# Feed-forward weights in 512-column chunks of half the contraction, gathered tokens times 512 columns, and all low parts of the experts on VectorE

## Chip, core and metric

The kernel is one program on one core of a Trainium2 chip. The metric is the device time in microseconds of one execution, from the runs of the program; lower is better.

## What is computed

Two layers of a decoder trunk, 256 tokens of width 1024, all in float32. Each layer has a mixer (one wide input projection, three causal token mixers, gates, an output projection) and a channel part: in layer 0 a dense SwiGLU of inner width 2816, in layer 1 eight SwiGLU experts of inner width 1408, of which each token takes two. Norms before and after each part are modulated by six vectors computed from a conditioning vector through `w_ada` (1024 x 6144 per layer).

```python
def swiglu(x, w_gate, w_up, w_down):
    return (jax.nn.silu(x @ w_gate) * (x @ w_up)) @ w_down
...
    for e in range(N_EXPERTS):
        out = out + combine[:, e:e + 1].astype(xf.dtype) * swiglu(xf, w_gate[e], w_up[e], w_down[e])
```

## The kernel before

**Products in three parts.** A float32 matrix is split in two: a high part, rounded to the format `fp32r` that TensorE multiplies at full pace, and a low part, the difference of the original and the high part. Each product is the sum of high x high, high x low and low x high (`mm3`). For weights ScalarE makes the high part by a copy (`high_part`, line 1226), and VectorE or GpSimd the low part by a subtraction (`lower_part`, line 566).

**Weights.** They stream from memory through `ring`, six slots of 1 MB (128 partitions x 2048 columns), loaded by SyncE in the order of the list `LOADS`, and in the experts of `ORDER`. A slot is loaded again when its last reader has signalled (`wait_used`). The high parts have three buffers, `wh`; a high part can be written when TensorE is done with the piece three before. The low parts have six, `wl`. In the dense layer VectorE makes the low parts of gate and GpSimd those of up and down. In the experts each piece is cut in two: GpSimd takes the first half of its columns, VectorE the second (`lower_by`).

**Feed-forward.** A unit is 1408 inner columns: the dense layer has two (`DENSE_UNITS`), each expert is one. A unit is walked in chunks of 256 inner columns, five of them and one of 128 (`F_CHUNKS`). A slot holds all 1024 rows of 256 columns of gate or up, or 256 rows of down. The order is gate and up of a chunk, then down of the chunk before (`ORDER`). The gate and up products of one 128-column tile share a PSUM bank, and tiles take turns in banks 0 to 2; down adds up in banks 4 to 7. ScalarE takes the sigmoid when gate and up of a chunk are both done; VectorE multiplies (lines 1729 and 1733, in `hidden`), ScalarE makes the high half `hidh`, VectorE the low half `hidl` (line 1741).

**The two ways of an expert.** Each engine reads how many tokens an expert has. Over 128: `unit("moe", e)` works on all 256 tokens, with weights as the stationary operand and 256 tokens moving. Else `few_tokens(e)`: a selection matrix gathers the tokens (`gather`, for expert e+1 during expert e, after chunk 2), VectorE scales and shifts them (line 1752), ScalarE and VectorE split them (`xgh`, `xgl`). They are the stationary operand, and 256 weight columns move; gate fills the first half of a bank, up the second. TensorE turns the hidden values before down, and the result is spread back over 256 rows by another product (`ygh`, `ygl`, `selT`). Four instructions of VectorE add it to the sum (line 1768).

**Modulation of layer 1.** It is computed beside the dense layer. `w_ada` comes in slots of 512 rows x 512 columns; VectorE sums eight row blocks, scaled by the condition, into 512 columns (lines 1523 and 1525), TensorE sums over the partitions (`ada_product`), and VectorE reads the result (`ada_read`, lines 1542 and 1548). There are twelve such sums, two for each two chunks.

All engines run their own list in order and wait on semaphores, so an instruction that waits holds up all behind it on its engine.

## Time and profile before

| | us |
|---|---|
| three runs, median | 1428.01 |
| lowest, highest | 1416.15, 1430.58 |
| the profiled execution | 1416.91 |
| its span (first to last instruction) | 1415.1 |

In the profile PE is TensorE, PEld its weight loads, DVE VectorE, ACT ScalarE, POOL GpSimd, SP SyncE. A group `ps<-wh,xgh` is a matmul into PSUM with `wh` moving and `xgh` stationary. PEclk is the clock granted to TensorE, 1.00 being 2.4 GHz and 0.50 being 1.2 GHz.

### The profile page before, as it was taken

The numbers are of one execution on the slowest core, as the hardware profiler recorded it, in microseconds if no ns is written. First come the engines' busy times: TensorE is split into PE (matmuls) and PEld (weight loads), VectorE is DVE, ScalarE is ACT, GpSimd is POOL, SyncE is SP. The second block draws the span as 40 slices with busy tenths as digits, with TensorE's granted clock in tenths as the row PEclk, the third lists the DMA queues.
The fourth block names the chain that finished last, engine by engine and source line by source line (L and its number), as shares of the span: only waits on it lengthen the run. The fifth ranks groups of instructions, "written<-read, shape, count | busy, mean of one in ns | idle before, by whom it ended". The sixth has DMA issues, their size and how long they took to land.

```text
span 1415.1 us, 20885 instructions
## 1 busy us (share of the span) xinstructions
PE 1205.4 (85%) x8054; PEld 1082.3 (76%) x8055; DVE 978.0 (69%) x1306; ACT 647.3 (46%) x721; POOL 737.9 (52%) x226
## 2 busy tenths in 40 slices
PE   5786888886998996797989669999798989899995
PEld 2676787766987984796977568899687888778784
DVE  2888756358977896547225539663596988988896
ACT  1423454334333333345651516543456575756663
POOL 0435533133453466285331408665386887878783
PEclk9878988997998998898999759999899999999998
DMA  9786445344978787253231508764578787878781
GB/s 310 221 265 206 152 150 178 134 157 148 308 245 289 251 264 236 90 179 119 91 103 60 178 13 274 239 205 151 176 249 264 249 300 254 296 247 268 245 272 74
DMA packets 228054, 286.96 MB, mean 203 GB/s; under 512 B 9972, under 2 KB 196492, under 8 KB 227852
## 3 DMA queue, kind: packets, MB, share of 16 engines
q1 hardware_dynamic: 227676, 284.83, 61.4%
q8 instruction: 57, 0.93, 0.3%
q0 software_dynamic: 304, 1.05, 0.3%
q14 instruction: 17, 0.14, 0.0%
HBM read 284.82 MB, written 1.05 MB: 202 GB/s over the span
## 4 chain that ended last, share of the span: by engine, by line
PE 42%; DVE 34%; issue 11%; DMA 6%; ACT 6%; SPq 1%; DVEq 0%; ACTq 0%
PE ps L734 41%; DVE wl L566 12%; DVE acc L1506 5%; ACT wh L1226 2%; DMA ring<-in_w_ada 2%; DMA ring<-in_w_up_dense 2%; DVE acc L1525 2%; DVE big L1752 1%; DVE hidl L1741 1%; DVE xn L1585 1%; DVE big L1729 1%; DVE acc L1523 1%; DVE top L1584 1%; DVE big L1644 1%; DVE big L1658 1%
## 5 line engine op out<-in xcount | busy, mean ns | idle before, releaser
L566 POOL TENSOR_TENSOR wl<-ring,wh 128x1024 fp32r<-128x1024 f32 (+2 forms) x216 | 732.0, 3400 | 656.5 <-ACT wh L1226 654.1
L1226 ACT ACTIVATE wh<-ring 128x2048 fp32r<-128x2048 f32 (+1 forms) x228 | 407.8, 1789 | 349.5 <-PE ps L734 139.0
L566 DVE TENSOR_TENSOR wl<-ring,wh 128x1024 fp32r<-128x1024 f32 (+2 forms) x156 | 326.2, 2106 | 73.3 <-ACT wh L1226 70.8
L734 PE MATMUL ps<-hTh,wh 128*128 128x256 f32 x976 | 278.5, 285 | 1.7 <-DVE hTl L1493 1.7
L734 PE MATMUL ps<-hTl,wh 128*128 128x256 f32 x976 | 274.5, 281 | 0.0
L734 PE MATMUL ps<-hTh,wl 128*128 128x256 f32 x976 | 274.4, 281 | 0.0
L734 PE MATMUL ps<-wh,xgh 128*128 128x256 f32 (+1 forms) x672 | 196.0, 292 | 6.0 <-issue 5.7
L734 PE MATMUL ps<-wh,xgl 128*128 128x256 f32 (+1 forms) x672 | 191.2, 284 | 0.0
L734 PE MATMUL ps<-wl,xgh 128*128 128x256 f32 (+1 forms) x672 | 191.1, 284 | 0.0
L734 PEld LDWEIGHTS ps<-hTh,wh 128*128 128x128 f32 x976 | 186.7, 191 | 5.7 <-issue 5.2
L734 PEld LDWEIGHTS ps<-hTl,wh 128*128 128x128 f32 x976 | 186.8, 191 | 0.2
L734 PEld LDWEIGHTS ps<-hTh,wl 128*128 128x128 f32 x976 | 186.7, 191 | 0.0
L734 PE MATMUL ps<-wh,hidh 128*128 128x512 f32 x286 | 116.8, 408 | 30.8 <-DVE hidl L1741 29.2
L734 PEld LDWEIGHTS ps<-wh,xgh 128*128 128x128 f32 x672 | 130.8, 195 | 15.1 <-issue 7.3
L734 PEld LDWEIGHTS ps<-wl,xgh 128*128 128x128 f32 x672 | 131.0, 195 | 0.3
L734 PEld LDWEIGHTS ps<-wh,xgl 128*128 128x128 f32 x672 | 130.6, 194 | 0.3 <-issue 0.3
L734 PE MATMUL ps<-wl,hidh 128*128 128x512 f32 x286 | 112.9, 395 | 0.0
L734 PE MATMUL ps<-wh,hidl 128*128 128x512 f32 x286 | 112.7, 394 | 0.0
L1506 DVE SCALAR_TENSOR_TENSOR acc<-ring,cond,acc 128x256 f32<-128x256 f32 x133 | 103.9, 781 | 4.8
L734 PE MATMUL ps<-wh,hTh 128*128 128x256 f32 (+2 forms) x256 | 84.8, 331 | 17.4 <-DVE hTl L1493 9.3
L734 PEld LDWEIGHTS ps<-wh,hidh 128*128 128x128 f32 x286 | 54.3, 190 | 49.5 <-DVE wl L566 18.1
L734 PE MATMUL ps<-wl,hTh 128*128 128x256 f32 (+2 forms) x256 | 83.6, 327 | 0.0
(232 smaller groups left out, 1785.6 us busy)
## 6 DMA issues: line engine op xcount, KB each, us to landing
ring<-in_w_ada SPq DMA_DIRECT2D x48, 1024.0 KB, 7.6
ring<-in_w_gate_moe SPq DMA_DIRECT2D x40, 1024.0 KB, 5.4
ring<-in_w_up_moe SPq DMA_DIRECT2D x40, 1024.0 KB, 5.4
ring<-in_w_down_moe SPq DMA_DIRECT2D x40, 1024.0 KB, 5.0
ring<-in_w_in SPq DMA_DIRECT2D x38, 1024.0 KB, 5.3
ring<-in_w_gate_dense SPq DMA_DIRECT2D x10, 1024.0 KB, 10.5
ring<-in_w_up_dense SPq DMA_DIRECT2D x10, 1024.0 KB, 8.2
ring<-in_w_down_dense SPq DMA_DIRECT2D x10, 1024.0 KB, 5.1
```

What stands on the lines that cost most here:

```text
L566: eng.tensor_tensor(low_of(key)[:, a:b], ring[:, slot(key), a:b], high_of(key)[:, a:b].bitcast(F32), ALU.subtract)\
L734: return pe.matmul(o, a, b, start=start, stop=stop, **kw)
L1226: act.activation(high_of(key), ring[:, slot(key), 0:width(key)], ACT.Copy).then_inc(high, 1)
L1506: i = dve.scalar_tensor_tensor(out=o, in0=w[:, k, :], scalar=cond[:, k:k + 1], in1=o, op0=ALU.mult, op1=ALU.add)
L1523: s = dve.tensor_scalar(o, w[:, i, :], cond[:, k:k + 1], None, ALU.mult)
L1525: s = dve.scalar_tensor_tensor(out=o, in0=w[:, i, :], scalar=cond[:, k:k + 1], in1=o, op0=ALU.mult, op1=ALU.add)
L1584: link(dve.max(top8[:, :], s))
L1585: link(dve.match_replace(s, top8[:, :], s, TAKEN))
L1644: link(dve.tensor_tensor(gate(0, m), gate(0, m), gate(1, m), ALU.add))
L1658: i = dve.tensor_tensor(resid[:, t, c], src, gtg[:, g, c], ALU.mult)
L1729: last = dve.tensor_tensor(gsig[:, c], g, sig[:, c], ALU.mult)
L1741: dve.tensor_tensor(hidl[:, ch % 2, 0:n], src, hidh[:, ch % 2, 0:n].bitcast(F32), ALU.subtract).then_inc(hid_low, 1)
```

## The change

**Chunks and slots.** Chunks are 512 columns wide: two of 512 and one of 384. A slot of gate or up holds 512 rows x 512 columns (half of the contraction, h = 0 or 1), so a chunk has two pieces of each kind, and `ORDER` has 18 entries: pieces 0 to 3 are gate and up of chunk 0, 4 to 7 of chunk 1, 8 and 9 down of chunk 0, 10 to 13 gate and up of chunk 2, 14 and 15 down of chunk 1, 16 and 17 down of chunk 2. Pieces have 2048 columns, those of the last chunk's gate and up 1536, piece 17 has 1024. The number of pieces per unit is 18 as before.

```diff
     NADA = 6 * D // 256
-    F_CHUNKS = [(256 * j, min(256, FE - 256 * j)) for j in range((FE + 255) // 256)]
-    FT = FE // P
-    UNIT = 3 * len(F_CHUNKS)
+    KH = KD // 2
+    F_CHUNKS = [(512 * j, min(512, FE - 512 * j)) for j in range((FE + 511) // 512)]
+    NCH = len(F_CHUNKS)
+    UNIT = 6 * NCH
     assert UNIT % NS == 0
...
-    ORDER = [("gate", 0), ("up", 0)]
-    for ch in range(1, NCH):
-        ORDER += [("gate", ch), ("up", ch), ("down", ch - 1)]
-    ORDER.append(("down", NCH - 1))
+    ORDER = []
+    for ch in range(NCH):
+        ORDER += [("gate", ch, 0), ("gate", ch, 1), ("up", ch, 0), ("up", ch, 1)]
+        if ch > 0:
+            ORDER += [("down", ch - 1, 0), ("down", ch - 1, 1)]
+    ORDER += [("down", NCH - 1, 0), ("down", NCH - 1, 1)]
+    PLACE = {entry: i for i, entry in enumerate(ORDER)}
+
...
+    def down_rows(ch, h):
+
+        return (0, 2) if h == 0 else (2, F_CHUNKS[ch][1] // P - 2)
+
+    PAIRS = [(0, 1), (4, 5), (2, 3), (6, 7), (10, 11), (8, 9)]
+    STEPS = DENSE_UNITS * NCH
+
+    def rows_step(n):
+
+        return 2 * PAIRS[n][0] // 4 in (2, 5)
...
         s = []
         for u in range(DENSE_UNITS):
-            for i, (kind, ch) in enumerate(ORDER):
-                s.append((kind, u, ch))
-                if i + 1 < len(ORDER) and ORDER[i + 1][0] == "gate" or i + 1 == len(ORDER):
-                    n = u * NCH + ch + (1 if kind == "down" and i + 1 < len(ORDER) else 0)
-                    s += [("ada", 1, 2 * n), ("ada", 1, 2 * n + 1)]
+            for kind, ch, h in ORDER:
+                s.append((kind, u, ch, h))
+                if kind != "down" and h == 1:
+                    i = 0 if kind == "gate" else 1
...
     def lower_by(key):
 
         if key[1] == "moe":
-            return {"gpsimd": (0, 4), "vector": (4, KD)}
+            return {"vector": (0, KD)}
         return {"vector" if key[0] == "gate" else "gpsimd": (0, KD)}
...
+            def half_columns(s, matrix, h, c0, w):
+
+                return sp.dma_start(place(s, w, KH), matrix[KH * P * h:KH * P * (h + 1), c0:c0 + w].rearrange("(k p) n -> p k n", p=P))
...
+                if key == ("in", 1, 6):
+                    wait_full(sp, "down", DENSE_UNITS - 1, 3)
+                    sp.dma_start(bands[:, :], consts[:, FIRST:]).then_inc(small_loaded, 16)
```

**Units on all tokens.** Gate fills banks 0 and 1, up banks 2 and 3. The sigmoid is taken when gate is done, no longer after up. VectorE's gated product and hidden product are one instruction each (`gate_product`, `hidden`).

```diff
+                def project(kind, ch):
...
-                        wait_split(pe, (kind, name, ch), e)
-                        wt = pair_tile((kind, name, ch), w)
-                        for r in range(w // P):
-                            f = 2 * ch + r
-                            if half == 0 and not (name == 0 and ch == 0):
-                                pe.wait_ge(hid_done, count(un, NCH, ch - 1 + r))
-                            for k in range(KD):
+                    nr = w // P
+                    if not (name == 0 and ch == 0):
+                        pe.wait_ge(hid_done if half else gate_prod, count(un, NCH, ch))
+                    if half:
+                        before_up(ch)
+                    for h in range(2):
+                        if h == 1 and not half and name != "moe" and name * NCH + ch > 0:
+                            summed_before(ch)
+                        wait_split(pe, (kind, name, ch, h), e)
+                        wt = pair_tile((kind, name, ch, h), w, KH)
+                        for r in range(nr):
+                            o = ps[:, 2 * half + r // 2, (r % 2) * T:(r % 2 + 1) * T]
+                            for kk in range(KH):
+                                k = KH * h + kk
                                 if name == 0 and ch == 0 and half == 0 and r == 0:
                                     wait_h(0, 1, k)
-                                last = mm3(ps[:, f % 3, half * T:(half + 1) * T], [x[:, k, r * P:(r + 1) * P] for x in wt],
-                                           tokens(k, slice(0, T)), k == 0, k == KD - 1)
+                                last = mm3(o, [x[:, kk, r * P:(r + 1) * P] for x in wt], tokens(k, slice(0, T)),
+                                           r % 2 == 0 and k == 0, k == KD - 1 and (r % 2 == 1 or r == nr - 1), skip_group_check=True)
                         last.then_inc(up_used if half else gate_used, 1)
```

**Few tokens.** Gathered tokens stay the stationary operand and 512 (or 384) weight columns move; gate has bank 0, up bank 1. Gathering comes after chunk 1. The last down products are in one piece, first half then second half of the output.

```diff
+                    w, b = F_CHUNKS[ch][1], int(kind == "up")
+                    pe.wait_ge(hid_done if b else gate_prod, count(un, NCH, ch))
+                    for h in range(2):
+                        wait_split(pe, (kind, "moe", ch, h), e)
+                        wt = pair_tile((kind, "moe", ch, h), w, KH)
+                        for kk in range(KH):
+                            k = KH * h + kk
+                            last = mm3(ps[:, b, 0:w], (xgh[:, k, :], xgl[:, k, :]), [x[:, kk, :] for x in wt], k == 0, k == KD - 1)
+                        last.then_inc(up_used if b else gate_used, 1)
...
 
                 for ch in range(NCH):
-                    pe.wait_ge(hid_done, count(un, NCH, ch - 1))
                     products("gate", ch)
                     if ch > 0:
                         turn_hidden(ch - 1)
                     products("up", ch)
                     if ch > 0:
-                        down(ch - 1)
+                        down(ch - 1, 0)
+                        if ch == NCH - 1:
+                            turn_hidden(ch)
+                        down(ch - 1, 1)
                     if ch == GATHER_AT:
                         for b in (4, 5):
                             pe.wait_ge(free[b], e + MOE_FIRST[b])
                         gather(e + 1, 4)
```

**Experts' low parts and scaling.** GpSimd has no work in the expert loop: VectorE makes all low parts, at the places written out in its list. ScalarE scales and shifts the gathered tokens.

```diff
+            def gathered_raw(e, b0):
+
+                act.wait_ge(gathered, e + 1)
+                for k in range(KD):
+                    last = act.activation(xraw[:, k * P:(k + 1) * P], ps[:, b0 + k // 4, (k % 4) * P:(k % 4 + 1) * P], ACT.Identity,
+                                          scale=modc[:, 1, 3, k:k + 1], bias=modc[:, 1, 2, k:k + 1])
+                    if k % 4 == 3:
+                        last.then_inc(xraw_ready, 1)
...
+                    if (kind, h) == ("gate", 1):
+                        act.wait_ge(gate_used, count(un, 2 * NCH, 2 * ch + 2))
                         if few:
-                            last = act.activation(sig[:, 0:w], ps[:, ch % 2, 0:w], ACT.Sigmoid)
+                            last = act.activation(sig[:, 0:w], ps[:, 0, 0:w], ACT.Sigmoid)
                         else:
-                            for r in range(w // P):
-                                last = act.activation(sig[:, r * T:(r + 1) * T], ps[:, (2 * ch + r) % 3, 0:T], ACT.Sigmoid)
+                            n = w // P * T
+                            last = act.activation(sig[:, 0:n], ps[:, 0:2, :].rearrange("p a b -> p (a b)")[:, 0:n], ACT.Sigmoid)
...
+                    if few and (kind, ch, h) == ("gate", GATHER_AT + 1, 0):
+                        gathered_raw(e + 1, 4)
+                    if few and (kind, ch, h) == ("up", NCH - 1, 1):
                         gathered_high(e + 1)
                     if few and i == UNIT - 1:
                         for half, b in enumerate((3, 7)):
                             act.wait_ge(few_sum, 2 * e + half + 1)
                             act.activation(ygh[:, half * 512:(half + 1) * 512], ps[:, b, :], ACT.Copy).then_inc(few_high, 1)
...
+            def gate_product(un, ch, few=False):
 
...
-                for g, _, c in tiles:
-                    last = dve.tensor_tensor(gsig[:, c], g, sig[:, c], ALU.mult)
-                last.then_inc(gate_prod, 1)
+                    n = w // P * T
+                    o, a, b = gsig[:, 0:n], ps[:, 0:2, :].rearrange("p a b -> p (a b)")[:, 0:n], sig[:, 0:n]
+                dve.tensor_tensor(o, a, b, ALU.mult).then_inc(gate_prod, 1)
+
+            def hidden(un, ch, few=False):
+
+                w = F_CHUNKS[ch][1]
                 dve.wait_ge(gate_prod, count(un, NCH, ch + 1))
-                for _, u, c in tiles:
-                    last = dve.tensor_tensor(hid[:, c], u, gsig[:, c], ALU.mult)
-                last.then_inc(hid_done, 1)
+                dve.wait_ge(up_used, count(un, 2 * NCH, 2 * ch + 2))
+                if few:
+                    o, a, b = hid[:, 0:w], ps[:, 1, 0:w], gsig[:, 0:w]
+                else:
+                    n = w // P * T
+                    o, a, b = hid[:, 0:n], ps[:, 2:4, :].rearrange("p a b -> p (a b)")[:, 0:n], gsig[:, 0:n]
+                dve.tensor_tensor(o, a, b, ALU.mult).then_inc(hid_done, 1)
...
+            def low_moe(i, e):
+
+                kind, ch, h = ORDER[i]
+                lower_part(dve, "vector", (kind, "moe", ch, h), e)
+
+            def low_next(e, *entries):
 
                 with dve.If(e < E - 1):
-                    lower_part(dve, "vector", (kind, "moe", 0), e + 1)
...
-                            for a in ada_of_step(n)[0:1]:
-                                ada_sum_pair(a)
-                            if ch < NCH - 1:
-                                lower_part(dve, "vector", ("gate", u, ch + 1))
+                            if n > 0:
+                                pairs_read(n - 1)
+                            pair_sum(n, 0)
+                            gate_product((u, 0), ch)
+                            pair_sum(n, 1)
                             hidden((u, 0), ch)
-                            for a in ada_of_step(n - 1)[0:1]:
-                                ada_read(1, a)
+                            if n + 1 < STEPS:
+                                lower_part(dve, "vector", ("gate", (n + 1) // NCH, (n + 1) % NCH, 0))
                             hidden_low((u, 0), ch)
-                        if u < DENSE_UNITS - 1:
-                            lower_part(dve, "vector", ("gate", u + 1, 0))
+                            if n + 1 < STEPS:
+                                lower_part(dve, "vector", ("gate", (n + 1) // NCH, (n + 1) % NCH, 1))
                         for b in range(4):
                             wait_full(dve, "down", u, b)
                             add_unit(b, u)
-                    ada_read(1, ada_of_step(DENSE_UNITS * NCH - 1)[0])
...
+                            gate_product(un, 0, few=True)
+                            low_moe(4, e)
+                            low_moe(5, e)
+                            hidden(un, 0, few=True)
+                            low_moe(6, e)
+                            low_moe(7, e)
+                            gate_product(un, 1, few=True)
+                            low_moe(8, e)
+                            hidden_low(un, 0, few=True)
+                            low_moe(9, e)
+                            hidden(un, 1, few=True)
+                            low_moe(10, e)
+                            low_moe(11, e)
+                            low_moe(12, e)
+                            low_moe(13, e)
+                            gate_product(un, 2, few=True)
+                            low_moe(14, e)
+                            hidden_low(un, 1, few=True)
+                            low_moe(15, e)
+                            hidden(un, 2, few=True)
+                            low_moe(16, e)
                             gathered_low(e + 1)
+                            hidden_low(un, 2, few=True)
+                            low_moe(17, e)
+                            low_next(e, 0)
                             for half, b in enumerate((3, 7)):
                                 dve.wait_ge(few_high, 2 * e + half + 1)
```

**Modulation.** There are six steps, one for each wide chunk, each with two 512-column sums (`pair_sum`), read at the next step (`pairs_read`). TensorE's products for them stand between the halves of gate. The **pooling bands** have their own tensor, whose place the wider hidden buffers share in the feed-forward parts; it is loaded again (1 MB) after piece 6 of the second mixer's input projection.

How VectorE's list moves in the first chunk of the dense layer (`acc` is the modulation sum, `big` from `ps` the gated and the hidden product, `wl` a low part, `hidl` the hidden low half). VectorE there before:

```order
231 L1523 TENSOR_SCALAR acc<-ring,cond 128x512
232 L1525 SCALAR_TENSOR_TENSOR acc<-ring,cond,acc 128x512 x7
233 L566 TENSOR_TENSOR wl<-ring,wh 128x2048
234 L1729 TENSOR_TENSOR big<-ps,big 128x256 x2
235 L1733 TENSOR_TENSOR big<-ps,big 128x256 x2
236 L1741 TENSOR_TENSOR hidl<-big,hidh 128x512
```

VectorE in the same chunk after the change:

```order
231 L1626 TENSOR_SCALAR acc<-ring,cond 128x512
232 L1628 SCALAR_TENSOR_TENSOR acc<-ring,cond,acc 128x512 x7
233 L1857 TENSOR_TENSOR big<-ps,big 128x1024
234 L1626 TENSOR_SCALAR acc<-ring,cond 128x512
235 L1628 SCALAR_TENSOR_TENSOR acc<-ring,cond,acc 128x512 x7
236 L1869 TENSOR_TENSOR big<-ps,big 128x1024
237 L574 TENSOR_TENSOR wl<-ring,wh 128x2048
238 L1876 TENSOR_TENSOR hidl<-big,hidh 128x1024
239 L574 TENSOR_TENSOR wl<-ring,wh 128x2048
```

The low part of the next gate stood before the gated product and stands behind the hidden product; a second modulation sum stands between the two products.

VectorE at the end of an expert with few tokens (`xgl` is the split of the next expert's gathered tokens). Before:

```order
651 L566 TENSOR_TENSOR wl<-ring,wh 128x1024
652 L1741 TENSOR_TENSOR hidl<-ps,hidh 128x256
653 L1723 REGISTER_ALU
654 L1729 TENSOR_TENSOR big<-ps,big 128x128
655 L1733 TENSOR_TENSOR big<-ps,big 128x128
656 L565 REGISTER_ALU
657 L566 TENSOR_TENSOR wl<-ring,wh 128x512
658 L1745 COMPARE_AND_BRANCH
659 L565 ISA
660 L566 TENSOR_TENSOR wl<-ring,wh 128x1024
661 L1745 UNCONDITIONAL_BRANCH
662 L1741 TENSOR_TENSOR hidl<-ps,hidh 128x128
```

VectorE at the same place after the change:

```order
602 L574 TENSOR_TENSOR wl<-ring,wh 128x2048
603 L1863 REGISTER_ALU
604 L1869 TENSOR_TENSOR big<-ps,big 128x384
605 L573 REGISTER_ALU
606 L574 TENSOR_TENSOR wl<-ring,wh 128x2048
607 L1891 ISA
608 L1893 TENSOR_TENSOR xgl<-big,xgh 128x512
609 L1891 REGISTER_ALU
610 L1893 TENSOR_TENSOR xgl<-big,xgh 128x512
611 L1876 TENSOR_TENSOR hidl<-ps,hidh 128x384
612 L573 REGISTER_ALU
613 L574 TENSOR_TENSOR wl<-ring,wh 128x1024
```

A full piece stands behind the hidden product, and the split of the gathered tokens now stands ahead of the hidden low half and the last piece.

## Rows read from the trace of the kernel before

**Rows 1.** The page, its head and the busy shares of its part 1
```profile
span 1415.1 us, 20885 instructions
PE 1205.4 (85%) x8054; PEld 1082.3 (76%) x8055; DVE 978.0 (69%) x1306; ACT 647.3 (46%) x721; POOL 737.9 (52%) x226
```

**Rows 2.** Windows by stage; columns: window, us, busy us of each engine, PEclk, DMA share, GB/s
```profile
333.00:558.50 225.50, 208.98 (x1416) 190.23 (x1416) 183.91 (x187) 81.28 (x77) 112.54 (x26) 0.95 0.77 255
909.60:1012.00 102.40, 93.26 (x670) 87.04 (x669) 51.23 (x62) 42.13 (x42) 52.51 (x19) 0.97 0.56 176
1149.30:1213.10 63.80, 58.81 (x410) 53.08 (x409) 57.20 (x55) 40.10 (x38) 50.94 (x19) 1.00 0.83 270
1213.10:1278.15 65.05, 60.13 (x410) 54.21 (x409) 58.03 (x57) 40.09 (x37) 50.96 (x19) 0.97 0.81 267
1278.15:1343.40 65.25, 60.31 (x412) 54.34 (x411) 55.45 (x54) 40.12 (x38) 51.88 (x19) 0.97 0.81 265
```

**Rows 3.** Groups of one few-token expert, 1149.3 to 1213.1 us (busy, mean ns | idle before)
```profile
L566 DVE TENSOR_TENSOR wl<-ring,wh 128x1024 fp32r<-128x1024 f32 x15 | 36.7, 2465 | 2.7 <-ACT wh L1226 2.5
...
L566 DVE TENSOR_TENSOR wl<-ring,wh 128x512 fp32r<-128x512 f32 x3 | 3.3, 1095 | 0.0
...
L1768 DVE SCALAR_TENSOR_TENSOR big<-ps,comb,big 128x512 f32<-128x512 f32 x4 | 2.7, 743 | 0.0
L1752 DVE TENSOR_SCALAR big<-ps,modc 128x128 f32<-128x128 f32 x8 | 2.6, 396 | 0.0
```

**Rows 4.** Timeline of TensorE in three stretches; columns: start us, us, instruction
```profile
1156.08 0.28 PE L734 MATMUL ps<-wh,xgh 128*128 128x256 f32 x1
1156.20 0.28 PE L734 MATMUL ps<-wl,xgh 128*128 128x256 f32 x1
...
1160.00 0.39 PE L734 MATMUL ps<-wh,hidh 128*128 128x512 f32 x1
...
1160.45 0.39 PE L734 MATMUL ps<-wh,hidl 128*128 128x512 f32 x1
...
1195.16 0.27 PE L734 MATMUL ps<-wh,xgh 128*128 128x128 f32 x1
1195.27 0.28 PE L734 MATMUL ps<-wl,xgh 128*128 128x128 f32 x1
```

**Rows 5.** Waits of the same expert: us in total, times, longest
```profile
...
PEld ps L734 <- DVE wl L566: 3.8, 7, 1.1
PE ps L734 <- DVE hidl L1741: 2.9, 4, 0.8
DVE wl L566 <- ACT wh L1226: 2.5, 2, 2.1
PE ps L734 <- DVE ygl L1941: 1.8, 1, 1.8
```

**Rows 6.** Groups over the whole span, shapes kept apart
```profile
...
L1226 ACT ACTIVATE wh<-ring 128x2048 fp32r<-128x2048 f32 x196 | 374.6, 1912 | 322.8 <-PE ps L734 127.5 <-DMA ring<-in_w_gate_dense 67.5 <-DMA ring<-in_w_in 63.6
L1525 DVE SCALAR_TENSOR_TENSOR acc<-ring,cond,acc 128x512 f32<-128x512 f32 x84 | 65.2, 776 | 4.0 <-DMA ring<-in_w_ada 1.0
L566 DVE TENSOR_TENSOR wl<-ring,wh 128x2048 fp32r<-128x2048 f32 x10 | 22.9, 2288 | 16.0 <-ACT wh L1226 16.0
L1640 DVE TENSOR_TENSOR big<-ps,big 128x512 f32<-128x512 f32 x24 | 16.6, 690 | 41.3 <-PE ps L734 40.9
```

**Rows 7.** Dense layer: timeline of VectorE, of GpSimd, then waits in 333.0 to 558.5 us
```profile
349.01 4.69 DVE L1741 TENSOR_TENSOR hidl<-big,hidh 128x512 fp32r<-128x512 f32 x1 [0.78 <-ACT hidh L1277]
...
348.54 4.61 POOL L566 TENSOR_TENSOR wl<-ring,wh 128x2048 fp32r<-128x2048 f32 x1 [0.44 <-ACT wh L1226]
...
PE ps L734 <- DVE hidl L1741: 8.8, 2, 6.0
PE ps L734 <- DVE gtg L1542: 3.9, 1, 3.9
PE ps L734 <- DVE modc L1548: 3.7, 4, 1.9
```

471 lines of the change are left out of this document (262 added, 209 removed).

## The prediction

> **What bounds the kernel now.** I read the page's head first [rows 1]: TensorE is busy 85% of the span, so it is the first suspect, but a share over the span hides stages. Next the windows, cut by stage [rows 2]. The dense layer is 225.5 us with TensorE busy 209.0. The expert with over 128 tokens takes 102.4 us, TensorE busy 93.3. An expert with few tokens takes 63.8 to 65.3 us, TensorE busy 58.8 to 60.3, VectorE 55.5 to 58.0, GpSimd 51; the DMA share is 0.81 to 0.83 there. Cut at the turned selection that opens each pass of the expert loop, only one of the eight passes is the long kind (670 matmuls against 410), so seven experts take the few-token way. Four resources are close together in it, and TensorE leads.
>
> Third, what TensorE's time is made of. The durations of single matmuls overlap, so I read the distance from one start to the next [rows 4]: 0.12 us with 256 columns, 0.11 with 128, and 0.45 for two with 512, so 0.225. A column costs 0.44 ns at 512, 0.47 at 256, 0.86 at 128: narrow products pay for the loading of their stationary half. Fourth, the waits of the same expert [rows 5]: TensorE waits in the queue of its weight loads 3.8 us for low halves from VectorE, 2.9 for the low half of the hidden values, 1.8 for the split result. It is idle for 5.0 us of 63.8 in all [rows 2].
>
> **Products of the few-token experts.** Before: 5 chunks of 256 and one of 128, gate and up, 8 blocks of the contraction, 3 products: 240 x 0.12 + 48 x 0.11 = 34.1 us. After: 96 products of 512 at 0.225 (the spacing that the down products show) = 21.6 us, and 48 of 384. No row shows 384 columns: between 0.12 (as 256) and 0.225 (as 512) they cost 5.8 to 10.8 us; I take the middle, 0.172, 8.3 us. Sum 29.9, so **4.2 us less per expert** (1.7 to 6.7). Down (66 products, 15 us), gathering (32 at 0.11, 3.5 us) and the rest (some 3.5 us) stay. TensorE's own work goes from 56.3 to 52 us. Before, the expert lasted 64.7 (mean of three [rows 2]), so about 8 us are waits and joints.
>
> The page "TensorE: Matmul & The Clock Gate" of the Trainium skill (section Back-to-back issue gap) gives N/2.4 + 2.5 ns for an isolated product: 216 ns at 512, near the 225 here. By it 384 columns would take 162.5 ns, an estimate that would put the sum some 0.5 us per expert lower.
>
> **VectorE takes over the low parts.** GpSimd's half goes. An expert has 33,792 columns of weights: 13 pieces of 2048, four of 1536 and one of 1024. One 2048-column piece on VectorE is 2.29 us [rows 6]; by columns 1536 is 1.72, 1024 about 1.2: together 37.9 us. Before, VectorE spent 36.7 + 3.3 us on half of that work [rows 3], since a 1024-column piece took 2.47 on average, twice the 1.15 that half of 2.29 would be. So VectorE does twice the work in two us less. Removed from it: scaling the gathered tokens, 2.6 us, now ScalarE's. What stays is 57.2 - 36.7 - 3.3 - 2.6 = 14.6 us at most. So VectorE comes to at most 52.5 us, and less by what was blocking: about 49.
>
> Why were they so long? In the dense layer a 512-column subtraction of VectorE took 4.69 us beside a GpSimd subtraction of 4.61 that began 0.5 us before it [rows 7]: it stood until GpSimd was done. "SBUF — State Buffer" in the Trainium skill (The single rule, and its bullets) says that an instruction with two SBUF inputs and a GpSimd one exclude each other for a whole instruction; the trace agrees, 4.69 against 4.61. That rule speaks for the expert part and against the dense part, where GpSimd keeps its work.
>
> **Where TensorE will wait in such an expert.** Three buffers hold high parts, so a piece goes: TensorE done with the piece three before, ScalarE 1.91 us, VectorE 2.29 us [rows 6]. TensorE takes 2.7 us per half chunk, so it needs a piece 5.4 us after that release; 4.2 plus semaphores just fits, and the line 4.2 + 2.7 over three buffers is 2.3 us per piece, below 2.7. Misses come where a queue has something else in between. (a) At the start of an expert four additions (2.7 us [rows 3]), the selection and piece 2 stand ahead of piece 3: about 1.3 us. (b) In the last chunk ScalarE scales the gathered tokens (2.6 us, by VectorE's row) between a piece and the sigmoid, and the half chunk is shorter (2.1 us): about 3 us before the down products. (c) Piece 17 stands behind the split of the gathered tokens and of the hidden values: about 2 us before the last down products. (d) the split result, about 1 us as now (1.8 [rows 5]). That is 7.3 us, against 8 before; from nothing waited (0) to 10. **Gain per expert 4.5 us, 31.5 for seven.** DMA: same bytes in about 60 us, a share of about 0.88 (0.82 x 64.7 / 60), with rows of 2 KB in place of 1 KB; I count nothing for it.
>
> **The large expert.** Same products (256 columns moving, 0.12 apart), gate and up banks apart. Low pieces come through one queue but TensorE takes 5.6 us per half chunk. Nothing, give or take 2.
>
> **Dense layer.** The number of products, of low parts and of modulation sums is unchanged; the order is not (rows of VectorE shown with the change). Before, the low part of the next gate stood ahead of the gated product. Now it stands behind the hidden product, which waits for the up weights to be used. Where down products follow, these 11 us (48 x 0.23) cover it. They do not after the first chunk of either unit, where gate(1) comes right after up(0): there TensorE waits for a 1024-column product (0.69 per 512 columns [rows 6], so 1.3 us), then 2.3 us of low part, 3.9 us with the signals; in the second unit the two modulation sums (sixteen steps of 0.78 [rows 6] and what blocks them) end some 2.5 us late, so 6.5. At the end of unit 0 the low half of the hidden values stands behind the low part of the next unit's gate, whose high part waits for the down weights: 1.9 + 2.3 + 0.8 + signals, 5.5 us. Sum 16; GpSimd in the way of one of them (up to 4.7 each) adds 5. So 21 us (10 to 30), against 16.4 that the present order waits in this stage [rows 7], which go: 8.8 for the hidden values' low half, 3.9 and 3.7 for modulation read late. **Plus 4** (-6 to +14).
>
> **The rest.** The pooling bands are loaded a second time (1 MB) in mixer 1, six slots ahead of their reader; at 48 products x 0.12 = 5.8 us a slot the reload has room. Nothing.
>
> **Sum.** 1416.9 (profiled execution, span 1415.1 [rows 1]) - 31.5 + 4 = 1389 us. The profiled execution lies 11 us under the median of the runs shown (1428.0); carried to it the sum is 1400. I take 1394, between.
>
> **Rivals.**
> *Waits vanish* (nothing late in VectorE's line): experts at 55 us, seven times 9.7 less, 68, dense equal: about 1350. For it: the line of 2.3 us per piece lies under 2.7. Against: the shared queues of (a) to (c).
> *The gain is taken back* (no change): TensorE is sooner ready than the pieces. If ScalarE, VectorE or DMA set the pace, 64.7 stays 63: seven times 1.7 less, dense +8: about 1413 on the profiled base, 1418 by the middle I use. For it: VectorE 49 to 52 and DMA 0.88 of 60 are both near TensorE's 52.
> *VectorE's single queue becomes the bound* (slower): every one of 18 pieces costs it, beside its work, a wait at the head for its high part, while the hidden products behind it wait too. At 49 + 18 x 1.0 = 67 us an expert the seven lose 16, dense +10: 1443 on the profiled base, about 1448 by the middle. It decides from about 0.9 us a piece. For it: GpSimd no longer runs beside, so every late high part now holds up the one queue. Against: VectorE waited only 2.5 us for high parts in 63.8 [rows 5].
> *GpSimd blocks each late low part in the dense layer*: +14 there, the experts as forecast: 1404. It stays inside the range.
>
> **Chances.** Forecast with its own spread (1372 to 1412): 0.62. Waits vanish 0.10. Taken back 0.16. VectorE bound 0.12. Range: 1366 to 1420. What a measurement of this kernel can tell from no change is about 1%. Faster by over that: 0.62 + 0.10, plus 0.02 of the third, 0.74; the same 0.15; slower 0.11.
>
> **What would show it.** Right: starts 0.225 apart at 512 columns, 0.16 to 0.18 at 384; few-token experts of 58 to 62 us; VectorE's 2048-column pieces at 2.3 us everywhere in them; TensorE's waits at the places (a) to (d); in the dense layer one wait for a low part by VectorE after the first chunk of each unit. Wrong: 512-column products further apart than 0.24; pieces above 2.5 us without GpSimd; ScalarE waiting for transfers in the experts; a dense layer above 240 us, or the large expert above 108.

## The result, and the profile after

The changed kernel takes **1439.4 us** (median of 4 runs, 1436.6 to 1446.2) against 1422.1 (4 runs) for the kernel before: ratio 1.013, 95% interval 1.009 to 1.017. It is slower, where 1394 us (1366 to 1420) had been forecast. TensorE has less work than before and is idle more [rows 1]:

```profile
span 1436.6 us, 18220 instructions
...
PE 1192.1 (83%) x7046; PEld 1044.7 (73%) x7047; DVE 895.7 (62%) x1110; ACT 662.4 (46%) x718; POOL 325.7 (23%) x82
```

The windows by stage of the changed kernel (columns as in [rows 2]): the dense layer up to its last down product, the expert with many tokens, and two with few.

```profile
329.61:605.36 275.75, 219.39 (x1400) 199.20 (x1401) 161.18 (x142) 75.91 (x53) 109.34 (x25) 0.87 0.60 209
...
962.10:1064.00 101.90, 94.05 (x675) 88.32 (x673) 54.09 (x37) 43.83 (x38) 0.00 (x0) 0.97 0.54 175
1064.00:1128.40 64.40, 60.11 (x273) 50.04 (x274) 46.15 (x37) 42.03 (x39) 0.00 (x0) 0.92 0.77 262
...
1248.70:1308.20 59.50, 53.67 (x265) 44.67 (x264) 47.85 (x38) 41.94 (x40) 0.00 (x0) 1.00 0.84 291
```

The experts got what was hoped for: from the first expert's turned selection to the last one's the kernel before took 506.6 us (836.8 to 1343.4), this one 473.2 (894.5 to 1367.7), 33.4 less. The dense layer went the other way: the window of 225.5 us [rows 2] became one of 275.8. TensorE is idle there for 56.4 us (275.8 - 219.4) in place of 16.5, and its mean granted clock is 0.87 in place of 0.95. The older window also takes in 2.3 us of modulation products behind the last down product; from the first product to the end of the down products the layer grew from 223.1 to 275.8 us, by 53.

The first expert starts 57.7 us later. Besides the 53 that is a dense layer that starts 3.5 us earlier, a step to layer 1's first transpose that is 3.8 us longer, and 4.8 us behind that transpose, 4.3 of them in layer 1's first row of input products (240 products, 29.8 us before and 34.1 after, at a granted clock of 0.94 and 0.81). With the 33.4 back and 2.8 in the tail, the profiled execution is 21.5 us longer (1438.4 against 1416.9).

TensorE's waits in the dense layer, where [rows 7] had 16.4 us:

```profile
PE ps L746 <- DVE wl L574: 30.8, 4, 11.8
PE ps L746 <- POOL wl L574: 20.3, 4, 6.7
PE ps L746 <- DVE hidl L1876: 5.3, 1, 5.3
```

One of them read in order of time, after the first chunk of unit 0 (the timeline of SyncE's queue, then of all engines but the weight loads, then of VectorE):

```profile
353.85 1.06 SPq L633 DMA_DIRECT2D ring<-in_w_up_dense  x2
```
```profile
353.52 1.23 DVE L1869 TENSOR_TENSOR big<-ps,big 128x1024 f32<-128x1024 f32 x1
...
357.09 0.37 PE L746 MATMUL ps<-hTh,wh 128*128 128x256 f32 x1 [3.68 <-DVE wl L574]
...
363.76 1.91 ACT L1310 ACTIVATE wh<-ring 128x2048 fp32r<-128x2048 f32 x1 [6.22 <-DMA ring<-in_w_up_dense]
...
365.58 1.04 ACT L1377 ACTIVATE hidh<-big 128x1024 fp32r<-128x1024 f32 x1
365.75 9.94 POOL L574 TENSOR_TENSOR wl<-ring,wh 128x2048 fp32r<-128x2048 f32 x2 [21.46 <-ACT wh L1310]
```
```profile
366.65 4.69 DVE L1876 TENSOR_TENSOR hidl<-big,hidh 128x1024 fp32r<-128x1024 f32 x1 [9.71 <-ACT hidh L1377]
371.27 6.58 DVE L574 TENSOR_TENSOR wl<-ring,wh 128x2048 fp32r<-128x2048 f32 x1
377.77 0.15 DVE L1674 TENSOR_TENSOR modc<-ps,bcol 128x8 f32<-128x8 f32 x1
```

The hidden product is done at 354.7. ScalarE's copy of it (L1377) begins at 365.6, since ahead of it in ScalarE's line stands the high part of up(1), whose transfer was only asked for at 353.85. Behind that copy stands VectorE's low half of the hidden values, and behind that, in VectorE's line, the low part of gate(1)'s second half. Both run beside GpSimd's low parts and take 4.69 and 6.58 us in place of about 1.2 (the same form in another run) and 2.3. TensorE, done with the first half at 364.2, goes on at 377.9.

### The profile page after: what moved, and what is told of

Its sections match the earlier page's. It is cut to its first block, busy times and chain, and to the rows that moved or that the text cites. A ratio compares the mean times of both kernels' runs of the same rounds, so it can differ in the third digit from the quotient of the medians.

```text
span 1436.6 us, 18220 instructions
## 1 busy us (share of the span) xinstructions
PE 1192.1 (83%) x7046; PEld 1044.7 (73%) x7047; DVE 895.7 (62%) x1110; ACT 662.4 (46%) x718; POOL 325.7 (23%) x82
## 4 chain that ended last, share of the span: by engine, by line
PE 56%; DVE 20%; issue 7%; ACT 7%; DMA 7%; POOL 1%; SPq 1%; DVEq 0%; ACTq 0%
PE ps L746 55%; DVE acc L1608 4%; ACT wh L1310 3%; DVE wl L574 3%; DMA ring<-in_w_down_dense 2%; ACT big L1325 2%; DMA ring<-in_w_up_dense 1%; POOL wl L574 1%; DVE xn L1711 1%; DVE big L1784 1%; DMA ring<-in_w_in 1%; DMA ring<-in_w_ada 1%; DVE top L1710 1%; DVE big L1770 1%; DVE x L1791 1%
## 5 line engine op out<-in xcount | busy, mean ns | idle before, releaser
L574 DVE TENSOR_TENSOR wl<-ring,wh 128x2048 fp32r<-128x2048 f32 (+1 forms) x156 | 340.7, 2191 | 189.3 <-ACT wh L1310 188.8
L574 POOL TENSOR_TENSOR wl<-ring,wh 128x2048 fp32r<-128x2048 f32 (+1 forms) x72 | 319.8, 4450 | 515.2 <-ACT wh L1310 515.1
L746 PE MATMUL ps<-hTh,wh 128*128 128x256 f32 x976 | 281.9, 289 | 32.6 <-DVE wl L574 30.8
L746 PE MATMUL ps<-wh,hidh 128*128 128x512 f32 x286 | 123.0, 430 | 48.6 <-DVE hidl L1876 25.2
L746 PE MATMUL ps<-wh,xgh 128*128 128x512 f32 (+1 forms) x336 | 130.5, 388 | 9.6 <-issue 6.3
L746 PE MATMUL ps<-wl,xgh 128*128 128x512 f32 (+1 forms) x336 | 126.9, 378 | 0.0
L746 PE MATMUL ps<-wh,xgl 128*128 128x512 f32 (+1 forms) x336 | 126.8, 377 | 0.0
L746 PE MATMUL ps<-wl,hidh 128*128 128x512 f32 x286 | 119.1, 416 | 0.0
L746 PE MATMUL ps<-wh,hTl 128*128 128x256 f32 (+2 forms) x256 | 85.2, 333 | 0.0
L746 PEld LDWEIGHTS ps<-wh,xgh 128*128 128x128 f32 x336 | 64.3, 191 | 23.5 <-issue 8.2
L1628 DVE SCALAR_TENSOR_TENSOR acc<-ring,cond,acc 128x512 f32<-128x512 f32 x84 | 71.7, 853 | 3.6 <-DMA ring<-in_w_ada 0.7
```

The lines of the kernel that those rows point to most:

```text
L574: eng.tensor_tensor(low_of(key)[:, a:b], ring[:, slot(key), a:b], high_of(key)[:, a:b].bitcast(F32), ALU.subtract)\
L746: return pe.matmul(o, a, b, start=start, stop=stop, **kw)
L1628: last = dve.scalar_tensor_tensor(out=o, in0=w[:, kk, :], scalar=cond[:, k:k + 1], in1=o, op0=ALU.mult, op1=ALU.add)
```

## The experiments

Twelve kernels. Unless said otherwise an edit is to the changed kernel. The kernel before ran beside each, and ratios are to it; "dense layer" is the window from its first product to the end of its last down product, by which the kernel before takes 223.1 us.

### The old dense layer with the new experts

```diff
+    D_CHUNKS = [(256 * j, min(256, FE - 256 * j)) for j in range((FE + 255) // 256)]
...
-                        unit(u, u)
+                        dense_unit(u)
...
-                        walk(u, u)
+                        dense_walk(u)
```

`dense_unit` and `dense_walk`, and VectorE's loop of the dense layer likewise, are those of the kernel before.

> The dense layer in 256-column chunks with whole contractions and the orders of the kernel before; experts, ScalarE's modulation of the gathered tokens and everything else as in the changed kernel. If the loss is made in the dense layer's new geometry and the experts' gain does not depend on it: the dense layer takes 225 us again (333 to 558), the first expert starts near 837 us, the few-token experts keep their 59.5 us, and the time is 1439 - 55 = 1384 us (1378 to 1392). Rival, that the experts owe part of their gain to what the new dense layer leaves behind, or that the loss sits in what both versions share (the reload of the constants, the regions that moved): 1400 us or more.

Measured: **1383.7 us, ratio 0.971 (0.967 to 0.976)**, faster than both kernels. The dense layer, in a window cut like the one of the kernel before, is 225.7 us (223.4 to the end of the down products), and a few-token expert keeps its 59.5:

```profile
333.00:558.70 225.70, 208.96 (x1412) 190.87 (x1411) 184.12 (x191) 81.42 (x79) 111.47 (x25) 0.94 0.76 254
1192.50:1252.00 59.50, 53.74 (x265) 44.77 (x264) 47.86 (x38) 41.96 (x40) 0.00 (x0) 1.00 0.84 291
```

So the loss is made in the dense layer's new geometry and orders, and the two halves of the change are independent: the experts, from the first turned selection to the last, take 470.8 us here and 473.2 in the changed kernel.

### The two orders of the dense layer

ScalarE's:

```diff
+                    if (kind, h) == ("up", 1) and name != "moe":
+                        hidden_high()
                     if name != "moe" or i + NP < UNIT:
                         high_after((kind, name, ch, h), e)
```

> The changed kernel; in the dense layer ScalarE copies the hidden values' high part ahead of the high part of the piece three places on. Theory A (ScalarE's line: the hidden copy stands behind a piece whose transfer is late, and VectorE's hidden low and next gate low behind it): the waits of 13.7 and 9.6 us ahead of the second half of gate 1 fall to about 4 us each, 1439 - 15 = 1424 us. Theory B (VectorE's line: the low part of the next gate's second half stands behind the hidden low in any case) and theory C (the ring: transfers come late since slots are given back late): within 3 us of 1439.

VectorE's (`low_gate(h)` is the low part of the next step's gate):

```diff
                             pair_sum(n, 1)
+                            if ch == 0:
+                                low_gate(0)
+                                low_gate(1)
                             hidden((u, 0), ch)
+                            if ch == 1:
+                                low_gate(0)
                             hidden_low((u, 0), ch)
+                            if ch == NCH - 1:
+                                low_gate(0)
+                            if ch > 0:
+                                low_gate(1)
```

> The changed kernel; in the dense layer VectorE makes both low parts of the next gate ahead of the hidden product where no down products lie between (first chunk of each unit), and after the hidden low in the last chunk of unit 0. Theory B: the waits of 4.0, 13.7, 7.9 and 9.6 us at gate 1 fall to 1 or 2 us each and the 5.6 us at the end of unit 0 to 3, some of it taken back by the late low parts of GpSimd: 1439 - 27 = 1412 us. Theory C (the ring): the stall only moves to up 1 and the down products, waits on GpSimd's low parts grow from 20 to 40 us, 1433 to 1440 us. Theory A (ScalarE's line) alone: 1433 to 1440 us too, but with a wait on VectorE's hidden low.

> Both orders at once. Theory A and B together: 1439 - 33 = 1406 us, PE's waits on VectorE's low parts in the dense layer from 31 us to under 6. Theory C (the ring): the dense layer keeps 265 us or more and the time is over 1430 us, with PE waiting for GpSimd's low parts and ScalarE for transfers.

Measured:

| | time, us | ratio (95%) | dense layer, us | first expert at |
|---|---|---|---|---|
| changed kernel | 1439.4 | 1.013 (1.009 to 1.017) | 275.8 | 894.5 |
| ScalarE's order | 1413.8 | 0.993 (0.990 to 0.997) | 254.3 | 869.3 |
| VectorE's order | 1413.2 | 0.989 (0.983 to 0.995) | 252.5 | 876.3 |
| both | 1403.9 | 0.986 (0.981 to 0.991) | 244.1 | 857.2 |

The last two columns are of one profiled execution each. Each theory was right that its own order is enough to remove the waits of 13.7 and 9.6 us: each takes a link out of the same chain, so the gains (26 and 26) do not add (35). Theory B was right in the time (1412 forecast) and only partly in the waits: of 7.9 us at gate 1 of unit 1 6.7 stay, and ahead of the first down products of unit 0 a wait of 3.8 becomes 8.4. ScalarE's is worth more than the 15 us I gave it, since both waits vanish whole and less of the stage runs at the lower clock (0.91 in the mean against 0.87). Theory C, which wanted over 1430, falls as the sole cause; but what is left has the mark it named, TensorE waiting for GpSimd, and the waits on VectorE's low parts are 10.6 us where under 6 was forecast:

```profile
PE ps L746 <- POOL wl L574: 21.0, 5, 7.0
PE ps L746 <- DVE wl L574: 10.6, 3, 6.6
```

The next runs start from the kernel with both orders, whose dense layer is 244 us, 21 more than in the kernel before.

### What the modulation and GpSimd cost in the dense layer

```diff
 (no_modulation_in_dense) dense_slots
-                    s += [("ada", 1, u * NCH + ch, i, 0), ("ada", 1, u * NCH + ch, i, 1)]
 (no_modulation_in_dense, modulation_loads_kept) pair_sum
-                            last = dve.tensor_scalar(o, w[:, kk, :], cond[:, k:k + 1], None, ALU.mult)
...
-                            last = dve.scalar_tensor_tensor(out=o, in0=w[:, kk, :], scalar=cond[:, k:k + 1], in1=o, op0=ALU.mult, op1=ALU.add)
...
+                    dve.memset(acc2[:, i, :], 0.0).then_inc(acc_done, 1)
```

> Both orders mended as in the run before, and the loads and the sums of layer 1's modulation are left out of the dense layer (24 transfers of 1 MB and 96 of VectorE's instructions; zeros go into the products in their place, so layer 1's modulation is only its bias). Theory C (what is left of the loss in the dense layer, 244 us against 225, is the ring: the modulation's slots stand between the pieces, and SyncE's queue holds the down pieces behind them): the waits on GpSimd's low parts, 20 us in the dense layer, fall under 5 us and the dense layer takes 222 to 228 us, 1404 - 19 = 1385 us. Theory D (GpSimd's own pace: 4.6 us for a low part, begun when ScalarE's high part is there): the waits on GpSimd stay above 14 us and the time at 1396 us or more.

> Both orders mended; layer 1's modulation is still transferred into its slots of the ring in the dense layer, but not summed (VectorE gives a slot back when it has landed; zeros go into the products). Read by the dense layer's length, 244 us with everything and 205 without loads and sums. Theory C1 (the transfers themselves crowd the ring): 235 us or more. Theory C2 (the sums hold the slots: beside GpSimd's low parts one of them takes as long as a low part, 5 us in place of 0.75): 205 to 215 us.

```diff
 (modulation_sums_kept) no slots, and in pair_sum
-                    w = ring[:, slot(key), :].rearrange("p (k n) -> p k n", k=KH)
+                    w = x[:, :, :].rearrange("p t (a n) -> p (t a) n", n=512)
```

> Both orders mended; layer 1's modulation is not transferred, its slots leave the ring, and VectorE makes the same 96 sums from the tokens that lie in SBUF (so layer 1's modulation has other values). Theory C1 (the transfers crowd the ring) and C2 (the sums hold slots of the ring): 205 to 214 us for the dense layer, since no slot is held any more. Theory C3 (VectorE's line by itself: late sums delay its low parts and TensorE's reading of them): 230 us or more, with TensorE's waits on VectorE's low parts.

```diff
 (gpsimd_lows_of_8_columns) lower_part; pair_tile gives the high half twice
+            if key[1] != "moe" and key[0] in ("up", "down"):
+                a, b = 0, 8
```

> Both orders mended; in the dense layer GpSimd's subtractions for the up and down pieces take 8 columns of 2048, and the products of their low halves read the high halves instead (left out: the low parts of the dense up and down weights). The modulation is transferred and summed as in the changed kernel. Theory D (what is left, 244 us against 205 without modulation, comes from GpSimd: 4.6 us a low part, and VectorE's sums held beside it): the dense layer falls to 215 us or less, no sum of VectorE above 1 us. Theory C1 (the transfers of the modulation crowd the ring, as the run with transfers and no sums, 233 us, suggests): 225 us or more, and what TensorE waits for ahead of the down products is then ScalarE's or the transfer's lateness.

With the modulation left out or altered (the first three) no expert has over 128 tokens, which alone is worth some 40 us, so these runs are read by the dense layer alone. The last three were executed once each. Windows of the dense layer, in the order above:

```profile
330.26:535.06 204.80, 203.77 (x1400) 186.82 (x1401) 65.87 (x70) 75.34 (x53) 107.08 (x25) 0.97 0.49 156
```
```profile
334.16:566.86 232.70, 208.00 (x1401) 189.54 (x1401) 75.73 (x70) 76.10 (x53) 106.70 (x25) 0.95 0.70 248
```
```profile
332.54:581.20 248.66, 210.77 (x1401) 192.36 (x1402) 179.33 (x142) 74.31 (x53) 112.48 (x25) 0.92 0.40 129
```
```profile
333.34:545.03 211.69, 203.46 (x1401) 186.16 (x1402) 118.56 (x142) 76.09 (x53) 10.60 (x25) 0.98 0.77 273
```

Without modulation TensorE is idle for 1.0 us of 204.8, though GpSimd still spends 107 us on its low parts: GpSimd's pace alone costs nothing. Theory C had the waits right and the length 17 us too long (222 to 228 us). With transfers and no sums it is 233, under the 235 of C1 and far over the 215 of C2; with sums and no transfers 249, where C3 (VectorE's line, late by itself) holds. Either is enough to bring the waits back, and the two do not add: with both the layer takes 244. With both kept but GpSimd's low parts cut to 8 columns it is 212: of the 39 us between 205 and 244, 32 need GpSimd. Theory D holds in its numbers.

That run takes away two things at once: what GpSimd holds up on VectorE, and the time that every up and down piece waits for its own low part. The run with transfers and no sums shows that the second counts by itself. VectorE has no sum there that could be held, and TensorE still waits for GpSimd:

```profile
PE ps L746 <- POOL wl L574: 21.4, 5, 7.3
```

So the shares of the two are open. The 39 us are measured from a layer without modulation, which the kernel before has too. Which part of the new geometry makes the 21 us that lie between 244 and 223 was not separated.

How GpSimd reaches TensorE is in the third run (sums kept, nothing transferred for them), ahead of a wait of 11 us. Timelines of GpSimd, VectorE, ScalarE:

```profile
419.20 9.37 POOL L572 TENSOR_TENSOR wl<-ring,wh 128x2048 fp32r<-128x2048 f32 x2 [6.77 <-ACT wh L1308]
...
419.58 4.52 DVE L1627 TENSOR_SCALAR acc<-x,cond 128x512 f32<-128x512 f32 x1
424.13 9.71 DVE L1629 SCALAR_TENSOR_TENSOR acc<-x,cond,acc 128x512 f32<-128x512 f32 x7
433.76 0.95 DVE L1870 TENSOR_TENSOR big<-ps,big 128x768 f32<-128x768 f32 x1
...
434.74 0.85 ACT L1362 ACTIVATE hidh<-big 128x768 fp32r<-128x768 f32 x1 [12.18 <-DVE big L1870]
435.50 1.89 ACT L1308 ACTIVATE wh<-ring 128x2048 fp32r<-128x2048 f32 x1
```

Eight sums that take 5.9 us undisturbed (0.48 and seven of 0.75) take 14.2 beside two low parts of GpSimd: two of the eight are held, for 4.52 and 4.98 us. The hidden product stands behind them, ScalarE's line behind the hidden product, the next high part behind that, and GpSimd's own low part last. With GpSimd out of the way every sum takes its 0.75 (the fourth run, the tile acc in the dense layer; nanoseconds, least, median, most):

```profile
L1635 DVE SCALAR_TENSOR_TENSOR acc<-ring,cond,acc x84: 750/752/773, 336.2 to 521.8; 128x512 f32<-128x512 f32 x84
```

How much GpSimd holds does not tell the two kernels apart. The sums of the dense layer in the kernel before, then in the changed one:

```profile
L1525 DVE SCALAR_TENSOR_TENSOR acc<-ring,cond,acc x84: 750/752/2773, 336.0 to 546.2; 128x512 f32<-128x512 f32 x84
L1523 DVE TENSOR_SCALAR acc<-ring,cond x12: 474/3178/4831, 335.4 to 538.7; 128x512 f32<-128x512 f32 x12
```
```profile
L1628 DVE SCALAR_TENSOR_TENSOR acc<-ring,cond,acc x84: 750/752/5009, 332.4 to 576.6; 128x512 f32<-128x512 f32 x84
L1626 DVE TENSOR_SCALAR acc<-ring,cond x12: 471/477/4901, 331.9 to 571.2; 128x512 f32<-128x512 f32 x12
```

In the kernel before ten of the 96 are held, 30.8 us over their undisturbed lengths, and in the changed kernel three, 12.9 us; VectorE is busy for 183.9 us in the layer before and 161.2 after. Yet TensorE is idle there for 16.5 us before and 56.4 after. What counts is which instruction is held, and what stands behind it.

### The order of the slots

In chunks with down products, the second pair of modulation slots behind the down slots, its sum at the end of VectorE's chunk:

```diff
-                if kind != "down" and h == 1:
-                    i = 0 if kind == "gate" else 1
+                if kind == "gate" and h == 1:
+                    s += [("ada", 1, u * NCH + ch, 0, 0), ("ada", 1, u * NCH + ch, 0, 1)]
+                if kind == "down" and h == 1 and ch < NCH - 1:
+                    s += [("ada", 1, u * NCH + ch + 1, 1, 0), ("ada", 1, u * NCH + ch + 1, 1, 1)]
```

> Both orders mended, and in the chunks with down products the ring's second pair of modulation slots stands behind the down slots, its sum at the end of VectorE's chunk. Nothing is left out. Theory C: the down pieces are asked for when the first half of the gate piece is used and not the second, some 5 us earlier, and the waits of 6.4 and 7.3 us ahead of the down products of the last chunks fall to 2 us: 1404 - 9 = 1395 us. Theory D (GpSimd's pace): those waits keep 5 us or more, 1401 to 1406 us. A third way: the late sum holds up PE's own product of it, then a new wait on VectorE's sums shows in the second half of a gate, 1404 or more.

Measured: 1423.2 us, ratio 1.001 (0.998 to 1.003), 19 slower than the kernel it starts from, outside what C and D had forecast. The waits of 6.4 and 7.3 us did go (to 0.7 and none), and new ones of 15.9 and 12.8 us stand one piece later. VectorE, then SyncE's queue:

```profile
413.50 3.18 DVE L1634 TENSOR_SCALAR acc<-ring,cond 128x512 f32<-128x512 f32 x1
416.71 17.22 DVE L1636 SCALAR_TENSOR_TENSOR acc<-ring,cond,acc 128x512 f32<-128x512 f32 x7
```
```profile
426.57 7.75 SPq L636 DMA_DIRECT2D ring<-in_w_ada  x2
434.37 1.02 SPq L640 DMA_DIRECT2D ring<-in_w_down_dense  x2
```

The modulation slots are given back by sums that GpSimd holds up (17.2 us for seven), and the last down pieces now stand behind them in SyncE's queue. That is C2's mechanism, in this order of slots. The third way that I had written was right in kind and not in place.

### The last instruction before layer 1

```diff
-                if scale:
+                if scale and n < STEPS - 1:
...
+                if l == 1:
+                    scaled(1, 1)
```

> Both orders mended, and VectorE's last step of the layer-1 modulation (128x8, 4.0 us beside a low part of GpSimd where the same form alone takes 0.3) moved from the end of the dense layer to after layer 1's first modulate. Theory E (the changed pairing put an instruction with two SBUF inputs on the chain between the layers, where GpSimd holds it up): PE's wait on VectorE's norm falls from 18.3 to 14 or 15 us, 1404 - 4 = 1400 us. Rival: the next instruction with two SBUF inputs is held up instead, the wait stays within 1 us, 1403 to 1405 us.

Measured: 1404.5 us against 1403.9; TensorE's wait falls from 18.3 to 18.0. The rival holds: in the changed kernel the 128x8 instruction is held 4.02 us, and the next one with two SBUF inputs is held after it. Taking the first away only hands the hold on.

```profile
606.93 8.96 POOL L574 TENSOR_TENSOR wl<-ring,wh 128x2048 fp32r<-128x2048 f32 x2 [2.86 <-ACT wh L1310]
```
```profile
607.44 4.02 DVE L1657 SCALAR_TENSOR_TENSOR modc<-modc,gcol 128x8 f32<-128x8 f32 x1
611.38 0.14 DVE L1560 TENSOR_SCALAR var<-ss 128x1 f32<-128x1 f32 x1
611.45 5.00 DVE L1784 TENSOR_TENSOR big<-big,gtg 128x512 f32<-128x512 f32 x1
```

The same place with the 128x8 instruction moved away (two instructions that take 0.69 each undisturbed), and in the kernel before, where only one low part of GpSimd runs there:

```profile
582.01 7.09 DVE L1789 TENSOR_TENSOR big<-big,gtg 128x512 f32<-128x512 f32 x2
```
```profile
558.42 4.51 POOL L566 TENSOR_TENSOR wl<-ring,wh 128x2048 fp32r<-128x2048 f32 x1 [2.38 <-ACT wh L1226]
```

### Where the experts' gain is from

The first run (old dense layer, new experts) with half of each low part by GpSimd again:

```diff
-            return {"vector": (0, KD)}
+            return {"gpsimd": (0, 4), "vector": (4, KD)}
```

> The dense layer of the kernel before and the experts in 512-column chunks as in the first run (1384 us), but half of each of the experts' low parts by GpSimd again. Theory F (the experts' gain is the 512-wide products and their fewer instructions): a few-token expert takes 60 to 61 us, 1384 + 7 = 1391 us or less. Theory G (the gain is GpSimd out of VectorE's way): 63 to 65 us each, 1384 + 30 = 1414 us or more.

And the kernel before with the opposite line:

```diff
-            return {"gpsimd": (0, 4), "vector": (4, KD)}
+            return {"vector": (0, KD)}
```

> The kernel before with one edit: the experts' low parts by VectorE alone, chunks of 256 columns kept. It fills the table of chunk width and GpSimd: 256 with GpSimd 65 us a few-token expert, 512 with GpSimd 69, 512 without 59.5. Theory G (all of the experts' gain is GpSimd out of the way): 59 to 61 us, 1423 - 35 = 1388 us. Theory H (it pays only together with the wider products, since TensorE is already busy 59 to 60 us of 65 in the old geometry): 62 to 64 us, 1423 - 12 = 1411 us.

Measured: 1445.0 us (ratio 1.016, 1.012 to 1.021) and 1399.3 (0.988, 0.985 to 0.992). From the first expert to the last:

| | low parts halved with GpSimd | by VectorE alone |
|---|---|---|
| 256-column chunks | 506.6 us (before) | 491.6 |
| 512-column chunks | 522.0 | 470.8 |

GpSimd out gains 15.0 us with the old chunks and 51.2 with the new; the wide chunks cost 15.4 with GpSimd and gain 20.8 without. The lower row has the other parts of the new experts with it (ScalarE scales the gathered tokens, VectorE's list is another), so the 20.8 are not those of the width alone. F missed (1391 or less), G was right for the first run in the time (1414 or more) and too short for the expert (63 to 65 us forecast, 68.1 measured), and the second run fell between G and H: each part is worth more with the other. Windows of one few-token expert of the two (512 with GpSimd; 256 without):

```profile
1232.20:1300.30 68.10, 58.44 (x264) 46.67 (x264) 54.61 (x38) 41.98 (x40) 53.64 (x19) 0.95 0.76 254
```
```profile
1203.80:1265.40 61.60, 58.46 (x408) 53.70 (x408) 51.84 (x55) 40.01 (x38) 0.00 (x0) 0.97 0.85 281
```

## Why the prediction was wrong

**The experts: right in mechanism and place, a little small in size.** Forecast 4.5 us for each few-token expert, 31.5 for seven, and nothing for the large one. The 33.4 us measured between the first turned selection and the last cover six few-token experts, 5.5 us each, and 0.4 for the large one (101.9 us). The forecast's own terms give more than it took from them: 4.2 for the products and 8 - 7.3 for the waits are 4.9, not 4.5. 512-column products start 0.23 apart, the 384-column ones 0.17 (0.172 forecast). The later few-token experts take 59.5 us (58 to 62 forecast), the first three 67.6, 64.4 and 60.8, where the kernel before took 72.9, 68.8 and 68.5. VectorE's pieces, with no GpSimd beside them (groups of the expert at 1248.7 us), against 2.29 and 1.72:

```profile
L574 DVE TENSOR_TENSOR wl<-ring,wh 128x2048 fp32r<-128x2048 f32 x14 | 31.8, 2285 | 3.3 <-ACT wh L1310 3.2
L574 DVE TENSOR_TENSOR wl<-ring,wh 128x1536 fp32r<-128x1536 f32 x4 | 7.0, 1756 | 5.3 <-ACT wh L1310 5.3
```

The waits stood where I put them: 1.1 us at the start (1.3 forecast), 3.2 before the down products (3), 1.9 before the last ones (2), 0.9 for the split result (1). But the sum gave 4.2 of the 4.5 us to the products, and took that gain as one that does not depend on GpSimd. The table says otherwise: the same products with GpSimd beside them made the stage 15 us longer. The reason was half of one.

**The dense layer: the step that failed.** "Plus 4 (-6 to +14)" should have been plus 53. The sum put three things at nothing: what ScalarE's line adds ahead of the second half of gate(1), TensorE's waits for GpSimd's own low parts, and the change of clock. Line by line:
- 3.9 us after the first chunk of unit 0: measured 4.0. 5.5 at the end of unit 0: measured 5.6. 6.5 in unit 1: measured 7.9. These I had read from VectorE's line, and they are right or close.
- The second half of gate(1): not in the sum; measured 13.7 us in unit 0 and 9.6 in unit 1. I followed VectorE's line one piece too short (the low part behind the hidden low half), and never followed ScalarE's, where the copy of the hidden values stands behind a high part that waits for a transfer. Most of this is what the two order experiments took away, with what hung on it 35 us.
- Ahead of the down products: not in the sum; measured 3.8, 6.6, 3.9 and 7.0 us for GpSimd's low parts. I counted GpSimd's work as unchanged and so as free. The amount is unchanged. That the up and down pieces now come four in a row, behind a ring of six slots through which eight to twelve pass per chunk, is how I read the waits; no run changed this alone.
- GpSimd in the way: +5, as one hit. It was right as a mechanism and too small: the two held instructions of the first chain alone took 3.5 and 4.3 us longer (4.69 for 1.2, 6.58 for 2.3). With both orders, 32 us of 39 need GpSimd, by the holding and by the waits for its own low parts together. The holding works through what stands behind: whatever waits behind a held instruction is late, and the ring and ScalarE's line can carry that back to GpSimd.
- The clock: 0.87 against 0.95 over the stage, not in the sum. TensorE's busy time there grew by 10.4 us with fewer products shown. Right after the wait of 3.7 us the granted clock was 0.54, near the lower of the two levels (1.2 GHz of 2.4), and 256-column products started 0.21 us apart in place of 0.11. The window of 3.7 us right behind that wait:

```profile
357.00:360.70 3.70, 3.61 (x18) 3.65 (x19) 0.00 (x0) 0.54 (x1) 0.00 (x0) 0.54 1.05 387
```
A wait in the dense layer costs more than its length.
- The way to layer 1, not in the sum: TensorE's wait there grew from 13.9 to 18.3 us. Two of GpSimd's low parts run in it in place of one, and each holds an instruction of VectorE; that the new pairing ends on one with two SBUF inputs is not the cause, since moving it away left 18.0. The bands' reload ("nothing") showed no cost: the kernel that kept it ran at 1384.

TensorE's nine gaps in the stage add up to 62.1 us from start to start (56.4 idle), against the 21 that I summed. The rival nearest to the truth was GpSimd blocking each late low part, priced at 14 us. The one that ended slower blamed VectorE's single queue in the experts, where nothing of the kind happened: that its 1443 to 1448 us lie near the measured 1439 is chance. I had named "a dense layer above 240 us" as what would show me wrong; it was 276.

**The rule behind it.** "SBUF — State Buffer" in the Trainium skill (The single rule) lets a VectorE instruction with two SBUF inputs and a GpSimd one that reads SBUF exclude each other, and adds that the order of issue decides who waits. The traces agree for every kind met here: low parts (6.58 against 2.29 us), sums (up to 4.99 against 0.75), a 128x8 product (4.02). I had cited the rule and then charged one instruction for it, without following what would wait behind.

## What to carry to other kernels

When an order is rewritten, follow every in-order line that feeds the stalled engine, not only the one that was edited: here VectorE's, ScalarE's, GpSimd's and SyncE's hang on one another, and one late transfer passed through three of them. Price GpSimd beside VectorE over everything in VectorE's line during GpSimd's busy time, and ask of each instruction that can be held who waits behind it: the kernel before had more sums held (ten against three), and its TensorE was idle for 16.5 us of the layer against 56.4. And a change with two parts can be worth more split: the experts' half alone, with the old dense layer, is 2.9% faster than the kernel before and the whole 1.3% slower.

## What the runs showed of the hardware

- Beside an unbroken row of GpSimd subtractions, VectorE gets through about one 512-column sum for each of them. In the run with the down slots first (417 to 432 us) three sums in a row took 4.02, 4.99 and 4.99 us where 0.75 is normal, beside GpSimd instructions of 3.51, 5.08 and 5.07. That the two take turns is how I read the lengths; how the turn is decided was not tried.
- The cost does not scale with VectorE's instruction: 8 elements a partition waited 4.0 us.
- Splitting a low part between the two engines took a median of 2.59 us on VectorE and 3.38 on GpSimd in a 512-column expert (19 pieces, 14 of them of 1024 columns for each engine), longer than VectorE's 2.29 for a whole piece of 2048.
